# Order of the decayed keys' split and of the levels' exponents, and the last norm's scaling, in a hybrid decoder layer on eight cores

### Which function is being tuned?

```python
def _gla_chunk_step(state, inp):            # the GLA half of the mixer
    q, k, v, g = inp
    b = jnp.cumsum(g, axis=2)
    inter = jnp.einsum('bhcd,bhde->bhce', q * jnp.exp(b), state)
    diff = b[:, :, :, None, :] - b[:, :, None, :, :]
    decay = jnp.exp(jnp.where(causal, diff, -jnp.inf))
    scores = jnp.einsum('bhid,bhjd,bhijd->bhij', q, k, decay)
    intra = jnp.einsum('bhij,bhje->bhie', scores, v)
    b_last = b[:, :, -1, :]
    k_dec = k * jnp.exp(b_last[:, :, None, :] - b)
    state = jnp.exp(b_last)[..., None] * state + jnp.einsum('bhjd,bhje->bhde', k_dec, v)
    return state, inter + intra

def reference(x, mem, ...):
    h = _rmsnorm(x, g_mix)
    u = h @ w_in
    q, k, v, og, gk_lr, xr, xg = jnp.split(u, offsets, axis=-1)
    ...                                      # GLA and RG-LRU mixers
    x = x + y_mix @ w_mix_out
    x = x + CrossAttn(RMSNorm(x), RMSNorm(mem))
    x = x + ConvFFN(RMSNorm(x))
    return _rmsnorm(x, g_final)              # x * rsqrt(mean(x*x) + EPS) * g
```

### What does the change do?

On ScalarE the exponents of the seven levels go from right behind their absolute values to behind the seven `kd_hi`. On VectorE the remainder of weight tile `xt` 1 and the product `qe` go from ahead of `key(4)` and the `kd_lo` to behind `key(5)`. TensorE, in the product of chunk 0, waits for the fourth memory key at the start, the fifth before k 4 and the sixth before k 6, where before it waited for the fifth at the start and the sixth before k 6. In the last norm, the first half's sum times 1/D plus EPS is made while the second sum runs, and is the bias of the root, which takes the second sum as its input; VectorE scales the second half straight from PSUM by root and gain in one instruction, ScalarE scales the first half, and the two stores change engines.

```diff
--- before.py
+++ after.py
@@ -495,7 +495,7 @@
                     sp.wait_ge(s_gkp, 1)
                     sp.dma_start(mem_raw[:, :, :], memT).then_inc(s_mem, 16)
             sp.wait_ge(s_yo, 3)
-            sp.dma_start(y[:, 0:HALF], y_out[:, 0:HALF]).then_inc(s_store, 16)
+            sp.dma_start(y[:, HALF:], y_out[:, HALF:]).then_inc(s_store, 16)
             sp.wait_ge(s_store, 32)
 
 
@@ -798,9 +798,9 @@
                 ready(n)
                 pe.wait_ge(s_klo, c // 2 + 1)
                 for k in range(KT):
-                    if c == 0 and k % 6 == 0:
-
-                        pe.wait_ge(s_xke, 6 if k else 5)
+                    if c == 0 and k in (0, 4, 6):
+
+                        pe.wait_ge(s_xke, 4 if k == 0 else k // 2 + 3)
                     out = ps[:, (k // 2 + 2) % 4, k % 2 * 2 * P:(k % 2 + 1) * 2 * P]
                     for m, (w, kt) in enumerate(((w_hi, kd_hi), (w_hi, kd_lo), (w_lo, kd_hi))):
 
@@ -1282,8 +1282,6 @@
 
             act.wait_ge(s_ex_in, 4)
             step(act.activation(lev[:, :, :, :], lev[:, :, :, :], ACT.Abs))
-            step.settle()
-            act.activation(lev[:, :, :, :], lev[:, :, :, :], ACT.Exp, scale=-scale).then_inc(s_ex, 1)
             round_weights("xt", 1)
 
             act.wait_ge(s_y, LRU_TILES)
@@ -1292,6 +1290,8 @@
                 act.activation(kd_hi[:, c, :], ps[:, 4 + c // 2, c % 2 * 2 * P:(c % 2 + 1) * 2 * P], ACT.Identity,
                                scale=srec[:, c:c + 1]).then_inc(s_khi, 1)
 
+            step.settle()
+            act.activation(lev[:, :, :, :], lev[:, :, :, :], ACT.Exp, scale=-scale).then_inc(s_ex, 1)
             for c in range(2, 5):
                 round_weights("xt", c)
             act.wait_ge(s_vt, 1)
@@ -1401,13 +1401,14 @@
                     act.wait_ge(s_out, FF_TILES)
                 act.activation(y_sq[:, b * HALF:(b + 1) * HALF], ps[:, OUT_BANK + b, :], ACT.Square,
                                accum_out=y_ss[:, b:b + 1]).then_inc(s_ysq, 1)
+            act.wait_ge(s_ysq, 2)
             act.wait_ge(s_yo, 1)
-            act.activation(y_rec[:, 1:2], y_rec[:, 0:1], ACT.Sqrt, scale=1.0 / D, bias=eps[:, 0:1]).then_inc(s_ystd, 1)
+            act.activation(y_rec[:, 1:2], y_ss[:, 1:2], ACT.Sqrt, scale=1.0 / D, bias=y_rec[:, 0:1]).then_inc(s_ystd, 1)
             act.wait_ge(s_yo, 2)
-            act.wait_ge(s_yg, 2)
-            act.activation(y_out[:, HALF:], y_out[:, HALF:], ACT.Identity, scale=y_rec[:, 1:2]).then_inc(s_act, 1)
+            act.wait_ge(s_yg, 1)
+            act.activation(y_out[:, 0:HALF], y_out[:, 0:HALF], ACT.Identity, scale=y_rec[:, 1:2]).then_inc(s_act, 1)
             act.wait_ge(s_act, step.n + 1)
-            act.dma_start(y[:, HALF:], y_out[:, HALF:]).then_inc(s_store, 16)
+            act.dma_start(y[:, 0:HALF], y_out[:, 0:HALF]).then_inc(s_store, 16)
 
 
         @block.vector
@@ -1639,12 +1640,6 @@
             dve.wait_ge(s_kq, 2)
             dve.tensor_tensor(qk[:, :, :], own_q, own_k, ALU.mult).then_inc(s_qk, 1)
 
-            rest_weights("xt", 1)
-
-            dve.wait_ge(s_ex, 4)
-
-            step(dve.tensor_copy(qe[:, :, 0:1], qq[:, :, HALO - 1:HALO]))
-            dve.tensor_tensor(qe[:, :, 1:], qe[:, :, 1:], own_q, ALU.mult).then_inc(s_qe, 1)
             key(4)
 
             for c in range(PRE):
@@ -1655,6 +1650,11 @@
                 if c + 1 == both:
                     ins.then_inc(s_klo, 1)
             key(5)
+            rest_weights("xt", 1)
+            dve.wait_ge(s_ex, 4)
+
+            step(dve.tensor_copy(qe[:, :, 0:1], qq[:, :, HALO - 1:HALO]))
+            dve.tensor_tensor(qe[:, :, 1:], qe[:, :, 1:], own_q, ALU.mult).then_inc(s_qe, 1)
             rest_weights("xt", 2)
             rest_weights("xt", 3)
             dve.wait_ge(s_ex, 5)
@@ -1829,17 +1829,14 @@
 
 
             dve.wait_ge(s_gain, 16)
-            for b in range(2):
-                hs = slice(b * HALF, (b + 1) * HALF)
-                dve.wait_ge(s_ysq, b + 1)
-                if b:
-                    dve.tensor_tensor(y_rec[:, 0:1], y_ss[:, 0:1], y_ss[:, 1:2], ALU.add).then_inc(s_yo, 1)
-                dve.tensor_tensor(y_out[:, hs], ps[:, OUT_BANK + b, :], gain_row[:, hs], ALU.mult).then_inc(s_yg, 1)
+            dve.wait_ge(s_ysq, 1)
+            dve.tensor_scalar(y_rec[:, 0:1], y_ss[:, 0:1], 1.0 / D, EPS, ALU.mult, ALU.add).then_inc(s_yo, 1)
+            dve.tensor_tensor(y_out[:, 0:HALF], ps[:, OUT_BANK, :], gain_row[:, 0:HALF], ALU.mult).then_inc(s_yg, 1)
             dve.wait_ge(s_ystd, 1)
             dve.reciprocal(y_rec[:, 1:2], y_rec[:, 1:2]).then_inc(s_yo, 1)
             dve.wait_ge(s_yo, 2)
-            dve.wait_ge(s_yg, 2)
-            dve.tensor_scalar(y_out[:, 0:HALF], y_out[:, 0:HALF], y_rec[:, 1:2], None, ALU.mult).then_inc(s_yo, 1)
+            dve.scalar_tensor_tensor(y_out[:, HALF:], ps[:, OUT_BANK + 1, :], y_rec[:, 1:2], gain_row[:, HALF:],
+                                     ALU.mult, ALU.mult).then_inc(s_yo, 1)
 
 
 def kernel(x, mem, g_mix, w_in, w_gk, b_gk, g_gla_head, conv_lru_w, conv_lru_b, w_rg_a, b_rg_a, w_rg_x,
```

### What does the profiler show before the change?

One profiled execution on the slowest core, in us unless ns is written; L12 is line 12 of the kernel. 1 busy time (PEld: TensorE's weight loads), 2 busy tenths in 40 slices (PEclk: granted clock), 3 DMA queues, 4 the chain that ended last, 5 costly groups with the idle time before them and its releaser, 6 DMA issues.

```text
span 378.6 us, 6216 instructions; the slowest of 8 cores (374.5 to 378.6 us)
## 1 busy us (share of the span) xinstructions
PE 363.8 (96%) x2402; PEld 314.7 (83%) x2402; DVE 243.3 (64%) x423; ACT 211.0 (56%) x343; POOL 90.3 (24%) x73
## 2 busy tenths in 40 slices
PE   5999999998999998999999999999999999999993
PEld 4766867776778997899899798899899888889982
DVE  3992497899994998423163111334569888887584
ACT  4991948699899638503014020425358676766554
POOL 2069000003010000980007676692330000000000
PEclk9799999999999998999999999999999999999998
DMA  8991750416045616820199999907998999999401
GB/s 183 338 323 46 225 166 28 140 55 221 3 139 183 178 57 208 261 91 2 55 258 336 336 339 345 325 9 251 270 318 330 312 331 327 334 346 322 141 0 55
DMA packets 22476, 77.50 MB, mean 205 GB/s; under 512 B 2672, under 2 KB 3504, under 8 KB 22320
## 3 DMA queue, kind: packets, MB, share of 16 engines
q1 hardware_dynamic: 21296, 73.70, 60.5%
q10 hardware_dynamic: 1152, 3.41, 2.9%
HBM read 76.58 MB, written 0.52 MB: 204 GB/s over the span
## 4 chain that ended last, share of the span: by engine, by line
PE 65%; DVE 16%; ACT 6%; DMA 5%; POOL 4%; issue 3%; SPq 0%; DVEq 0%; ACTq 0%; POOLq 0%
PE ps L591 19%; PE ps L1057 8%; PE ps L677 7%; PE ps L807 6%; PE ps L1094 6%; PE ps L601 4%; PE ps L956 4%; DMA raw_h<-wstream 3%; POOL w_lo L519 3%; DVE w_lo L1421 2%; DVE lru_xc L1521 2%; DMA raw_own<-wstream 2%; DVE lru_ix L1544 1%; PE ps L638 1%; POOL w_hi L514 1%
## 5 line engine op out<-in xcount | busy, mean ns | idle before, releaser
L514 POOL TENSOR_SCALAR w_hi<-raw_own 128x1024 fp32r<-128x1024 f32 x12 | 16.0, 1342 | 110.1 <-DVE lru_ix L1544 53.4
L1421 DVE TENSOR_TENSOR w_lo<-raw_own,w_hi 128x1024 fp32r<-128x1024 f32 x27 | 32.5, 1218 | 1.8 <-ACT w_hi L1136 1.8
L1136 ACT ACTIVATE w_hi<-raw_own 128x1024 fp32r<-128x1024 f32 x23 | 23.9, 1053 | 4.9 <-DMA raw_own<-wstream 2.8
L591 PEld LDWEIGHTS ps<-ht,raw_early 128*128 128x128 f32 x208 | 24.6, 190 | 0.6
L591 PE MATMUL ps<-ht,raw_early 128*128 128x130 f32 x208 | 24.9, 274 | 0.0
L601 PE MATMUL ps<-a_hi,w_hi 128*128 128x512 f32 x64 | 21.0, 409 | 0.0
L591 PEld LDWEIGHTS ps<-h_own,raw_own 128*128 128x128 f32 x160 | 18.5, 190 | 2.8 <-issue 2.8
L601 PE MATMUL ps<-a_lo,w_hi 128*128 128x512 f32 x64 | 19.9, 391 | 0.0
L601 PE MATMUL ps<-a_hi,w_lo 128*128 128x512 f32 x64 | 19.7, 390 | 0.0
L1057 PE MATMUL ps<-w_hi,ht_hi 128*128 128x512 f32 (+1 forms) x48 | 19.5, 407 | 0.0
L591 PE MATMUL ps<-h_own,raw_own 128*128 128x130 f32 x160 | 19.3, 277 | 0.0
(11 more groups left out here) (294 smaller groups left out, 1022.2 us busy)
## 6 DMA issues: line engine op xcount, KB each, us to landing
raw_own<-wstream SPq DMA_DIRECT2D x52, 512.0 KB, 7.4
raw_early<-wstream SPq DMA_DIRECT2D x28, 512.0 KB, 7.4
raw_h<-wstream SPq DMA_DIRECT2D x26, 512.0 KB, 8.3
raw_gla<-wstream SPq DMA_DIRECT2D x14, 512.0 KB, 8.9
x<-xT SPq DMA_DIRECT2D x7, 512.0 KB, 10.5
raw_own<-xtok SPq DMA_DIRECT2D x7, 512.0 KB, 5.9
raw_h<-wstream ACTq DMA_DIRECT2D x4, 512.0 KB, 6.0
mem_raw<-memT SPq DMA_DIRECT2D x1, 1024.0 KB, 4.8
```

The lines of the kernel that those rows point to most:

```text
L514: pool.tensor_scalar(w_hi[:, i % SPLIT, :], raw(n)[:, :], 1.0, 1.0, ALU.mult, ALU.mult).then_inc(s_hi["pool"], 1)
L591: mm = pe.matmul(out, w[:, k * P:(k + 1) * P], rhs(k), start=(i == 0), stop=(i == KT - 1))
L1136: act.activation(w_hi[:, i % SPLIT, :], raw(n)[:, :], ACT.Identity).then_inc(s_hi["act"], 1)
L1421: dve.tensor_tensor(w_lo[:, i % SPLIT, :], raw(n)[:, :], w_hi[:, i % SPLIT, :].bitcast(F32), ALU.subtract).then_inc(s_lo["dve"], 1)
```

### How fast was the old version?

| what | value |
|---|---|
| time, median of 3 runs (lowest, highest) | 379.88 us (379.42, 418.17) |
| the profiled execution's own time | 380.69 us |
| its span, slowest core (core 2) | 378.6 us |
| spans of cores 0, 3, 4, 5, 6, 7 | 374.5, 376.0, 377.5, 375.3, 377.8, 375.0 us |
| busy: TensorE, VectorE, ScalarE, GpSimd | 363.8 (96%), 243.3 (64%), 211.0 (56%), 90.3 (24%) us |
| granted TensorE clock of core 2, 140.0 to 147.38 us; 147.38 to 151.80; 151.80 to 157.0 | 1.00; 0.61; 1.00 |
| granted clock of cores 0, 1, 3, 4, 5, 6 from 148 to 152 us | 1.00 |
| idle of TensorE before the first of L807: cores 0, 2, 5, 7 | 1.8 us, released by `kd_lo` L1653 |
| the same on core 3; on cores 1 and 6; on core 4 | 0.9 us; 0.5 and 0.3 us (issue); none |
| TensorE's idle from 190 to 372 us, core 2 | 0.4 us (`w_lo` of GpSimd at L956), 0.3 us (`f_hi` at L1094) |

### What happened to the run time?

Change in run time: +1.3%.

| | before | changed |
|---|---|---|
| time, median | 379.89 us (6 runs) | 384.44 us (383.91 to 386.27, 6 runs) |
| ratio, 95% interval | | 1.0128 [1.0107, 1.0148] |
| the profiled execution's own time | 380.69 us | 386.27 us |
| span, slowest core | 378.6 us (core 2) | 384.4 us (core 7) |

The change makes the kernel slower by 1.3%. On the chips of the experiments many executions ran with a lower clock on pairs of cores; times are compared without them, which leaves a single time, given without a ratio, for three of the kernels (the one without the pause, the changed one again, the last norm alone), and the profiles of those three are of an execution with such pairs.

What follows compares the result with a forecast made beforehand. TensorE was taken as the bound, busy 96% of the slowest core's span. Gains of 0.5 us in the middle, 0.25 at the end and some 0.5 as core 2 no longer leads made 1.2 us: 378.6 us, range 377.0 to 379.9.

Steps and rivals of the forecast that it cites:

- The step that failed: Levels' products on VectorE: would end near 153.5 us, TensorE asking near 154.6, about 1 us of slack.
- The 1.80 us stop before chunk 0: TensorE's stop before the first product of decayed keys with x: would go, as low halves finish near 144.7 us.
- 0.25 us to the last norm: At the end: root follows ScalarE's own sum, without the 0.15 us addition and its hand-over; 0.25 us gained.
- the slowest core would gain little of the 1.8 us: In the middle: core 1, close behind core 2, waited only 0.5 us; slowest core comes to about 377.4 us.
- The predicted gain of 1.2 us in all: Whole kernel: 0.5 us in the middle, 0.25 at the end, some 0.5 as core 2 no longer leads; 0.3%.
- The rival: Before chunk 2: levels late for TensorE, stop of 1 to 2 us, lowered clock, 382 us; no separate chance given.

Runs made afterwards that it cites:

- the last norm alone: The kernel before with only the change of the last norm, the middle left as it was; 380.07 us, one execution.

### Why was the prediction wrong?

**The main cause.** The kernel became 1.3% slower (384.44 for 379.89 us, ratio 1.0128 [1.0107, 1.0148]) because on four of the eight cores profiled GpSimd's split of a weight tile and VectorE's seven level products (levels times keys and queries) held each other up, instruction by instruction. The products took 8.53 us in place of 2.50, TensorE stopped for 3.9 us before the product of chunk 2, and its 24 products behind that stop ran at a granted clock of 0.50 and took 5.49 us in place of 3.07. With GpSimd made to wait until the level products were done, and nothing else altered, the products took 2.50 us on all eight cores, the stop was gone, and the ratio was 1.000 [0.9965, 1.0036].

What they held each other up at, no run shows directly. The Trainium skill, "SBUF — State Buffer", section "SBUF: two separate sides", says that VectorE and GpSimd share one pair of SBUF ports as an exclusive lock, and that a VectorE instruction with two SBUF inputs takes it, for the whole instruction, against a GpSimd instruction that reads SBUF. This case's trace agrees on the kind of instruction and on the length: a level product with both inputs in SBUF took 2.62 us instead of 0.41 while GpSimd's `w_lo` of 2.45 us ran. It shows more than one instruction's wait on the other side, though: in the kernel before, GpSimd's `w_hi`, 1.05 us by itself, took 5.53 us, through all of VectorE's level products and a weight remainder.

**The step that failed.** The prediction let the levels' products on VectorE end near 153.5 us, with 1 us of slack before TensorE asks for them at chunk 2. It took their 2.5 us from the trace of before as fixed, and it moved ScalarE, VectorE and TensorE on the clock, but not GpSimd, which begins when TensorE is through with chunk 0. Where the products did take 2.5 us the slack was there, 1.4 us on the four fast cores. On the four others they took 8.53 us, and the slack became a stop of 3.9 us. The warning stood in the trace of before, here on core 0:

```profile
150.36 2.50 DVE L1665 TENSOR_TENSOR lev<-lev,kq 128x256 f32<-128x256 f32 x7
152.78 1.22 DVE L1421 TENSOR_TENSOR w_lo<-raw_own,w_hi 128x1024 fp32r<-128x1024 f32 x1
...
149.37 5.53 POOL L514 TENSOR_SCALAR w_hi<-raw_own 128x1024 fp32r<-128x1024 f32 x1 [43.08 <-PE ps L807]
...
157.35 1.05 POOL L514 TENSOR_SCALAR w_hi<-raw_own 128x1024 fp32r<-128x1024 f32 x1
```

The first of two equal instructions of GpSimd takes five times as long as the second: the engines were in each other's way there already, and GpSimd, which had time, was the one to wait. On four cores the change turned that round.

**Why half of the cores.** On each core on which GpSimd got in, VectorE had stood still and gone on again 1.7 to 3.3 us before GpSimd's request; in the changed kernel that is 0.2 us (0.75 us on two cores) at the sixth memory key, on the cores on which TensorE is late with it. On each core on which VectorE had run without a pause for 6 us or more, GpSimd waited it out. That holds for 17 colliding and 39 other cores, in seven profiled executions of six kernels; pauses between 3.3 and 6 us back did not occur. With the sixth key put behind one weight remainder, so that VectorE did not pause, no core collided, and one execution took 377.84 us, beside 384.11 and 379.32 us for the changed kernel and the one before, one each on the same chip. Why a pause so far back should decide, or what goes with it that does, is open. The first idea, that the request has to fall on the seam between two VectorE instructions, fell: with 0.34 us of useless work the request fell within an instruction, and the ratio was 1.015 [1.012, 1.0181]; and without the pause a request at the same place, to a few nanoseconds, did not get in.

**What was right.** The 1.80 us stop before chunk 0 was there to be removed, and is gone on all eight cores; the four cores without a collision ended at 371.7 to 374.5 us, against 374.5 to 376.0 us for the four fastest before. The prediction gave 0.25 us to the last norm, for the root that starts sooner. The root does start 0.28 us sooner after TensorE's last product (1.27 in place of 1.55 us, on all eight cores), and the end became some 0.3 us shorter: 0.1 us in the median core's span and 0.2 us in what the execution takes beyond the slowest core's span. That the slowest core would gain little of the 1.8 us fits as well, though no run isolates it: on four cores the stop had been 0.9 us or less, and with the collision away the ratio was 1.000. The predicted gain of 1.2 us in all is neither shown nor excluded by that run's interval.

**The rival.** The prediction's strongest way to the slower side was this very stop, levels late for TensorE with a lowered clock behind, at 382 us, outside its own range. Its size was too small, a stop of 1 to 2 us where 3.9 us came, and its reason was wrong: it took the levels to be late by their place in the order. With VectorE's order put back and only ScalarE's new order kept, the collision stayed (ratio 1.0133 [1.0104, 1.0163]), on the four cores on which VectorE had stood still for 0.07 to 0.58 us ahead of a weight remainder, and on no other. The range, 377.0 to 379.9 us, missed the time by 4.5 us: it had no part for a new wait.

### What carries over to other kernels?

When VectorE and GpSimd both work out of SBUF, a stretch of VectorE may not be moved with its durations from the old trace: look first for an instruction of either engine that takes several times what its twin takes elsewhere (here 5.53 us beside 1.05), and ask who would be on the critical path if the other engine won. Keep the filler work of GpSimd behind the VectorE work that TensorE waits for, by a semaphore, where there is time for it; here that took the 4.6 us of loss away. And look at all cores: the four fastest ended some 2 us sooner here (373.1 us on average, for 375.2), and the time went up by 4.6.

### What did the hardware show that was not expected?

GpSimd can be kept out by VectorE for a whole row of back-to-back instructions (5.53 us, where the instruction alone takes 1.05), and once it is in, the two alternate: of the seven products on the slowest core four were held up, two of them for over 2 us. Which of the two happened went with a pause of VectorE, 0.07 to 0.75 us long, that had ended 1.7 to 3.3 us earlier. A stop of TensorE of 1.8 us before chunk 0 lowered the granted clock on one core of four that had it (0.61 from 147.4 to 151.8 us on core 2 of the kernel before, whose first 24 products took 4.61 us in place of 3.22; 1.00 on cores 0, 5 and 7); behind the stop of 3.9 us it was lowered on every one of the four cores of the changed kernel (0.50, and 5.49 us for 24 products).
